# Identity matmuls that nobody reads in TensorE's idle stretches, and hyena outputs in interleaved halves

**Profiler page.** The page is one execution under the profiler, slowest core; times in us unless marked ns, Lnnn a source line. Parts: engine busy times, 40 slices in busy tenths (PEclk is TensorE's granted clock), DMA queues, the critical chain, the costliest instruction groups (busy, mean ns, idle before and its releaser), DMA issues. The chain is left out here.

```text
span 4769.5 us, 70505 instructions
## 1 busy us (share of the span) xinstructions
PE 4510.9 (95%) x30742; PEld 3316.6 (70%) x30742; DVE 2275.0 (48%) x3157; ACT 945.7 (20%) x1666; POOL 462.3 (10%) x372
## 2 busy tenths in 40 slices
PE   8998899889999999999999989989998999999999
PEld 6774455549999657777755567768876577777557
DVE  5662788656666333222225465568886432222001
ACT  3110377542222211111100021111110211111001
POOL 1210100000000001221100021100000012211000
PEclk9998799969999899999999999989999999999999
DMA  5341100120100121111144232111102211111214
GB/s 208 109 146 49 29 1 1 65 107 21 24 22 12 66 78 36 36 45 36 36 148 140 83 118 75 66 59 43 45 22 78 78 36 36 45 36 36 93 46 128
DMA packets 324285, 302.57 MB, mean 63 GB/s; under 512 B 57928, under 2 KB 281513, under 8 KB 323530
## 3 DMA queue, kind: packets, MB, share of 16 engines
q1 hardware_dynamic: 297242, 207.70, 14.6%
q0 software_dynamic: 12240, 52.43, 3.1%
q10 hardware_dynamic: 14496, 37.93, 2.2%
HBM read 236.29 MB, written 58.59 MB: 62 GB/s over the span
## 5 line engine op out<-in xcount | busy, mean ns | idle before, releaser
L551 PE MATMUL acc<-arena 128*128 128x288 f32 x7504 | 1839.1, 408 | 21.7 <-ACT arena L606 12.1
L551 PEld LDWEIGHTS acc<-arena 128*128 128x128 f32 x7504 | 1431.0, 191 | 428.2 <-issue 14.8
L664 PE MATMUL acc<-arena 128*128 128x384 f32 x1824 | 596.3, 489 | 7.6 <-PEq L126 5.0
L664 PEld LDWEIGHTS acc<-arena 128*128 128x128 f32 x1824 | 347.2, 191 | 258.8 <-issue 17.9
L816 DVE TENSOR_TENSOR arena<-acc,arena 128x576 f32<-128x576 f32 x44 | 33.3, 757 | 847.7 <-PE acc L551 847.7
L902 PE MATMUL acc<-arena 128*128 128x448 f32 (+1 forms) x1056 | 343.7, 488 | 2.6 <-PEq L777 2.6
L606 ACT ACTIVATE arena<-acc 128x576 f32<-128x576 f32 x201 | 130.6, 650 | 1080.6 <-PE acc L551 1080.6
L902 PEld LDWEIGHTS acc<-arena 128*128 128x128 f32 x1056 | 200.6, 191 | 143.6 <-issue 135.0
L1393 DVE TENSOR_REDUCE arena<-acc 128x1 f32<-128x1280 f32 (+1 forms) x144 | 195.3, 1358 | 81.0 <-PE acc L1301 65.9
L304 DVE SCALAR_TENSOR_TENSOR arena<-arena 128x512 f32<-128x512 f32 x280 | 207.3, 781 | 11.0 <-issue 0.4
L1813 PE MATMUL acc<-arena 64*64 64x128 f32 (+1 forms) x3456 | 186.6, 245 | 23.7 <-DVE arena L1964 21.4
(11 more groups left out here) (335 smaller groups left out, 5631.0 us busy)
## 6 DMA issues: line engine op xcount, KB each, us to landing
arena<-in_ffn_w SPq DMA_DIRECT2D x88, 512.0 KB, 5.1
arena<-in_ffn_w SPq DMA_DIRECT2D x22, 1408.0 KB, 7.0
arena<-in_ada_w POOLq DMA_DIRECT2D x24, 1024.0 KB, 5.6
arena<-scratch_x_d ACTq DMA_DIRECT2D x32, 576.0 KB, 9.3
arena<-in_ada_w ACTq DMA_DIRECT2D x8, 2048.0 KB, 9.8
scratch_z_d<-arena SPq DMA_DIRECT2D x28, 576.0 KB, 7.9
arena<-scratch_z_d SPq DMA_DIRECT2D x28, 576.0 KB, 4.8
scratch_x_d<-arena POOLq DMA_DIRECT2D x24, 576.0 KB, 4.1
```

Of the source, the lines that this page charges most:

```text
L551: last = pe.matmul(self.k.bank(bank + h, QC), left[:, q, :], right[:, q, h * QC:(h + 1) * QC], start=(q == 0 and p not in self.ON_TOP), st ...
L664: last = pe.matmul(k.bank(3 * (m % 2) + tc, TC), weight(m, kt), src(kt)[:, cols(tc)], start=(kt == 0), stop=(kt == n_k - 1))
```

**Starting point.**

| what | before |
|---|---|
| time, median of 3 | 4770.45 us (4757.95 to 4776.42) |
| profiled execution: time, span | 4771.31 us, 4769.5 us |
| mean granted TensorE clock | 0.965 |
| TensorE matmul busy | 4510.9 us, 95% |
| VectorE busy | 2275.0 us, 48% |
| ScalarE busy | 945.7 us, 20% |
| GpSimd busy | 462.3 us, 10% |

**Reference program.**

```python
x = x_prompt                      # and the same for x_sample
for l in range(DEPTH):            # DEPTH = 2
    h = _rmsnorm(x, norm1_g[l]) * (1 + sc1) + sh1
    out = _ab_mixer(h, ...) if l % 2 == 0 else _hyena_mixer(h, ...)
    x = x + gt1 * out
    x = _ffn_sub(x, sh2, sc2, gt2, norm2_g[l], ffn_w1[l], ffn_w3[l], ffn_w2[l])
...
# _diff_attend: 8 heads, two softmax maps each
p = jax.nn.softmax(s, axis=-1)
p = p[:, :, 0] - lam * p[:, :, 1]
# _hyena_mixer
u = x1 * _bidir_long_conv(v, filt[:, 0, 0], filt[:, 0, 1], lp['bias'][0])
u = x2 * _bidir_long_conv(u, filt[:, 1, 0], filt[:, 1, 1], lp['bias'][1])
return u @ lp['w_out'] + lp['b_out']
```

**Modification.** A helper issues n matmuls of the 128x128 identity by itself into a PSUM bank whose content nobody reads. It is called at the start of norms and between their matmuls, at the end of residual stages, around the value and key projections, before, in and after attention's first turns, and ahead of the RWKV scan, of hyena and of hyena's output projection. In hyena, VectorE gates two output blocks, scales two windows, gates the other two and scales the other two; TensorE turns two input blocks between the filters' second and third part instead of all four behind the last; and one wait for the prompt's output moves to the matmul that needs it.

```diff
+def hold_clock(k, pe, bank, n):
+    for _ in range(n):
+        pe.matmul(k.bank(bank, 128), k.ident, k.ident, start=True, stop=True)
...
 class NormHalves(Norm):
-    def tensor(self, pe):
+    def tensor(self, pe, idle=0):
         k = self.k
+        hold_clock(k, pe, 0, idle)
         for c, blocks in enumerate((1, 2, 3, 3)):
             pe.wait_ge(self.placed, blocks)
             pe.matmul(...).then_inc(self.spread, 1)
+            hold_clock(k, pe, 0, 4 if c == 3 else 2)
...
 def stage_residual(..., idle=0):        # TensorE's list
+            hold_clock(k, pe, 7, idle)
             for m in range(KT):
...
             last.then_inc(summed, 1)
+            hold_clock(k, pe, 0, 10)
...
 def stage_project(k, A, Y, scratch, norm, g):
-            norm.tensor(pe)
+            norm.tensor(pe, 40)
...
+            pe.wait_ge(g.out[11], g.n)
+            hold_clock(k, pe, 0, 34)
...
                 last.then_inc(v_ready, 1)
+            hold_clock(k, pe, 2, 12)
...
 def stage_keys(k, A, Y, consts, swapped):
+            hold_clock(k, pe, 7, 32)
             pe.wait_ge(row_in, 32)
...
+            hold_clock(k, pe, 7, 10)        # behind the last rotation
...
 def stage_attend(k, swapped):
+            hold_clock(k, pe, 7, 8)
             for n in range(PERIODS):
...
                 if ok(n):
                     scores(n, 1)
+                if n < 5:
+                    hold_clock(k, pe, 7, (10, 8, 6, 4, 4)[n])
...
+            pe.wait_ge(exped.sem, exped.at(N - 1, "m0"))
+            hold_clock(k, pe, 0, 20)
...
 def stage_rwkv(k, A, Y, scratch):
+            hold_clock(k, pe, 0, 16)
             pe.wait_ge(st_in, 32)
...
 def stage_hyena(k, A, consts, scratch, out_in):     # TensorE
             def filter_spectrum(m, f, part):
                 for at, b, c0, c1 in plan:
+                    if at == 4 and f == 0 and ok(m - 1):
+                        pe.wait_ge(dve_p.sem, dve_p.at(m - 1, "out"))
...
+            hold_clock(k, pe, 0, 50)
             pe.wait_ge(hd_set, 1)
...
-                        pe.wait_ge(dve_p.sem, dve_p.at(n, "out"))
                     filter_spectrum(n + 1, 0, "hi")
...
                     make_filter(n + 2, 0)
                     make_filter(n + 2, 1)
+                if ok(n + 1):
+                    ...
+                    for b in ORDER[0:2]:
+                        turn(b)
+                if ok(n + 2):
                     pe.wait_ge(dve_w.sem, dve_w.at(n + 2, "w0"))
                     make_filter(n + 2, 2)
                     pe.wait_ge(dve_w.sem, dve_w.at(n + 2, "w1"))
                     make_filter(n + 2, 3)
                 if ok(n + 1):
-                    for b in ORDER:
-                        ... (wait for b's output, then turn it)
+                    for b in ORDER[2:4]:
+                        turn(b)
...
                                                      # VectorE
-                if ok(n):
-                    for b in ORDER:
-                        out_latent(n, b)
-                if ok(n + 2):
-                    window(n + 2, 0)
-                    window(n + 2, 1)
-                    window(n + 2, 2)
-                    window(n + 2, 3)
+                for half in range(2):
+                    if ok(n):
+                        for b in ORDER[2 * half:2 * half + 2]:
+                            out_latent(n, b)
+                    if ok(n + 2):
+                        window(n + 2, 2 * half)
+                        window(n + 2, 2 * half + 1)
...
 def stage_hyena_out(k, A, scratch, x_stored, out_in):
-                   first=(...))
+                   first=(...), idle=14)
```

More of the change, by code:

```diff
@@ L609, in stage_residual @@
 def stage_residual(k, tag, src, n_k, wview, slab_at, sums_at, layer, sub, bias=None, x_from=None, src_from=(), x_to=None,
-                   first=None, ada=None):
+                   first=None, ada=None, idle=0):
     if ada:
@@ L2554, in _, with turn @@
                         inverse(n, 1, b).then_inc(pe_i.sem, 1)
+                if ok(n + 1):
+                    u = u_of(n + 1)
+                def turn(b):
+                    if ok(n):
+                        pe.wait_ge(dve_e.sem, dve_e.at(n, f"b{b}"))
+                    for kt in range(2):
+                        a = NP_ + RAD * 128 * kt + b
+                        for m in range(QT):
+                            last = pe.transpose(bank(b)[:, (kt * QT + m) * 128:(kt * QT + m + 1) * 128], u[:, m, a:a + RAD * 127 + 1:RAD], k.ident)
+                    last.then_inc(pe_t.sem, 1)
                 if ok(n + 2):
@@ L2561, in _ @@
                     make_filter(n + 2, 1)
+                if ok(n + 1):
+                    pe.wait_ge(v_in[((n + 1) // 2) % 2], 16 * QT * ((n + 1) // 4 + 1))
+                    if not ok(n):
+                        pe.wait_ge(act_f.sem, act_f.at(n + 1, "c1"))
+                    for b in ORDER[0:2]:
+                        turn(b)
+                if ok(n + 2):
                     pe.wait_ge(dve_w.sem, dve_w.at(n + 2, "w0"))
@@ L2761, in stage_hyena_out @@
                    WB, BIG, 1, 0, bias=COL["b_out"], x_from=scratch["x_d"], x_to=(scratch["x_d"], x_stored),
-                   first=(lambda kt: first[:, kt, :], out_in, 16 * (2 * QT + 1)))
+                   first=(lambda kt: first[:, kt, :], out_in, 16 * (2 * QT + 1)), idle=14)
 def build(nc, A, consts, Y, scratch):
```

**After the run.** Run time went up by 1.1%.

The changed kernel takes 4817.36 us (median of 8 runs, 4809.06 to 4826.54) against 4766.57 us before (8 runs beside it): a ratio of 1.0108, 95% interval 1.0095 to 1.0120. It is slower by some 51 us where 35 us less were forecast.

The account below looks back on a forecast made before the run. TensorE was taken to set the end nearly everywhere, with gains where its clock is low or it waits in hyena. Attention 10, borders 14 and hyena 11 made 35 us: 4735 us, between 4712 and 4760.

Parts of the forecast that it names:

- The price of an identity matmul, forecast as 0.17 us: Everywhere they are added: a matmul of the identity costs about 0.17 us, from four 128x128 operations taking 0.66 us.
- The 338 of them stand mostly where TensorE waits: Whole kernel: about 338 identity matmuls add 57 us of TensorE, most of them where it waits.
- 14 us from a higher clock at nine borders: Borders such as after the first output projection: a whole clock gives 1 to 2 us at each of some nine, 14 us.
- 10 us from attention: Attention's loop start: a clock kept high gives back 12 us over some seven heads, less 2 us for identity matmuls.
- 11 us from interleaving in hyena: Hyena: turning two blocks earlier shortens VectorE's 5.2 us wait by about 1.5 us in each of seven steps.
- The way to a slower time: Clock stays low, 160 identity matmuls delay real ones by 54 us, less hyena's 11: about 4813 us; slower had chance 0.06.

**Why the prediction was wrong.**

The forecast was 35 us less; measured are some 51 us more. The main cause is twofold, and each part was run by itself. About 30 us are identity matmuls that stand in TensorE's list ahead of real matmuls that were ready, or hold a block open at its end: without any of them the kernel is at 1.0044 of the time before instead of 1.0108. About 20 us are hyena, where one wait, moved behind other work, gathers two waits of TensorE of about 2 us into one of 4.1 us; behind it the granted clock falls to 0.50, and the second half of hyena's inverse transform takes 10.1 us instead of 7.2 in each step. With that wait moved alone, in the kernel before, the time is 1.0039 of before, and hyena takes 571.2 us instead of 551.0; with the gap filled by 14 identity matmuls, and none elsewhere, a step is back at 65.3 us and the kernel at 1.0014.

- *The price of an identity matmul, forecast as 0.17 us.* This term was mis-sized. It came from four operations of 128x128 that were transposes, one record each. A float32 product of the same shape is two records: 676 were added for 338 matmuls, some 0.23 to 0.25 us each at the whole clock and 0.5 to 0.6 us at the lower one.
- *The 338 of them stand mostly where TensorE waits.* This is the step that failed for the borders. A list is worked off in order, and the count was not set against the wait's length. Forty of them at the start ended 7 us after the norm's input was there, fifty ahead of hyena 7.7 us after theirs. In the norms two and then four stand between matmuls whose input comes without such a wait: the third norm took 10.3 us to the first product instead of 5.3, with the clock still at 0.53, and some 3 of these 5 us were left three groups of products later. Ten at the end of a residual stage keep its block open, since a block ends when all engines have ended: ahead of the third norm the next block began 3.9 us after TensorE's last sum (2757.53 to 2761.38) instead of 2.5 (2745.57 to 2748.07). Taking those of norms, residual ends, start and hyena's entry and exit away gave back some 23 of the 30 us.
- *14 us from a higher clock at nine borders.* Not seen: the stretches after the borders became longer. The products of the two SwiGLUs got 5.3 us shorter, but that is idle time which the late norms had taken up; counted from the norm's first matmul they are 0.5 and 1.5 us longer. The first projection got 7.7 us shorter, and 5.8 us without any identity matmul.
- *10 us from attention.* Not seen. The clock rose for some ten microseconds at the loop's start and then fell to 0.50 while matmuls were busy for all of the next ten. The keys and the way into the loop took 41.0 us instead of 37.2, 3.45 of them eight identity matmuls ahead of the first scores; attention itself took 424 to 429 us in the four profiled kernels with identity matmuls in it and 422 to 434 in the four without, so neither a gain nor a loss can be read there. Why the clock did not hold there is open: between the end of the block ahead and the loop TensorE cannot be given work, and it stood still there for 4.3 us, but no run took that gap away.
- *11 us from interleaving in hyena.* This step failed in its mechanism: VectorE's wait of 5.2 us for ScalarE's copy was read as a wait that the turned blocks hold up. They had ended before it began (3420.2 and 3422.0 us in a step of the kernel before), and TensorE had no pause there to win: it works from 3404.2 to 3430.8 us almost without a break. The wait is still 5.2 us after the change. With the clock held by other means (14 identity matmuls in the gap) a step took 65.3 us with the new order, 65.2 with the old one.
- *The moved wait.* The forecast did not price it at all. It took away a wait that cost nothing, since what followed had to wait for VectorE anyway, and so only moved idle time to one place, ahead of the half of the inverse that VectorE waits for.
- *The way to a slower time.* The forecast gave 4813 us for the case that the clock stays low and identity matmuls delay real ones. The time is near that by luck: only 30 us of the loss have this cause; hyena, credited there with 11 us less, gave the rest.

Of the Trainium skill the page "TensorE: Matmul & The Clock Gate" says, in the section "HAM oscillation — how this bites in real kernels", that a loop whose every pass holds a wait of TensorE which lets the clock be gated starts each pass cold. This trace agrees: one wait of 4.1 us in each step of hyena, 3.0 us lost in each of them.

**What to carry to other kernels.**

A filler pays only if it ends before the real work is ready: set its measured price, at the clock that rules there, against the measured wait, place by place, and take the price from a row of the same operation and type. A filler at the end of a block is not free either, since it holds the block open. Idle time of TensorE is not only a sum: look at how it is spread and at what stands behind it, since taking away a short wait that cost nothing can leave one long one ahead of work that others wait for. A wait that ends behind a busy engine's own work is not shortened by handing that engine the same work in another order.

**What the runs showed of the hardware.**

A wait of TensorE of 4.1 us (4.09 to 4.46) was followed by a granted clock of 0.50 in each of hyena's first seven steps, in four kernels (with the change, with its order alone, with the wait alone, and with fewer identity matmuls), and a step took 3.0 us longer. Filling 3.29 us of that gap, which left 0.97 us, kept it at 1.00. Shorter waits were not always safe: in the kernel before, waits of 1.81 us left it at 1.00, but one of 2.05 us did so in four steps and was followed by 0.50 in three; what decides between these no run shows. And busy is not enough to bring it back at once: in attention's start the clock was 0.50 in ten microseconds that matmuls filled wholly (530 to 540 us after the change), as it was before the change in a stretch busy for 7.83 of 10.
